# Expert gate and up weights read as eight adjacent rows per partition, in a one-core backbone step

## The diff under test

The gate and up matrices are read with partition p holding inputs 8p to 8p + 7, which are eight adjacent rows of 2 KB in memory, 16 KB in one run; before, they were eight rows of 2 KB that lie 256 KB apart. Both sides of the load are written as two-dimensional. The transposes of the gathered rows take every eighth column, from column k on, where they took columns 128k to 128k + 127. The down matrix is loaded as before.

```diff
-            eg = A["expert_gate"].rearrange("l e (k p) n -> p (l e k) n", p=P)
-            eu = A["expert_up"].rearrange("l e (k p) n -> p (l e k) n", p=P)
+            eg = A["expert_gate"].rearrange("l e (p k) n -> p (l e) k n", p=P)
+            eu = A["expert_up"].rearrange("l e (p k) n -> p (l e) k n", p=P)
             ed = A["expert_down"].rearrange("l e (k p) n -> p (l e k) n", p=P)
...
-                        sp.dma_start(e_w[u][0], eg[:, bass.ds(e * KD, KD), :]).then_inc(gu_in[u], 16)
-                        sp.dma_start(e_w[u][1], eu[:, bass.ds(e * KD, KD), :]).then_inc(gu_in[u], 16)
+                        sp.dma_start(flat(e_w[u][0]), eg[:, bass.ds(e, 1), :, :].rearrange("p e k n -> p (e k n)")).then_inc(gu_in[u], 16)
+                        sp.dma_start(flat(e_w[u][1]), eu[:, bass.ds(e, 1), :, :].rearrange("p e k n -> p (e k n)")).then_inc(gu_in[u], 16)
...
                         for k in range(KD):
-                            m = nc.tensor.transpose(ps[u][:, BT * k:BT * (k + 1)], e_x[u][:, P * k:P * (k + 1)], ident[0:BT, 0:BT])
+                            m = nc.tensor.transpose(ps[u][:, BT * k:BT * (k + 1)], e_x[u].rearrange("t (q k) -> t k q", k=KD)[:, k, :], ident[0:BT, 0:BT])
```

## The program it belongs to

```python
xb = jnp.concatenate([x, jnp.zeros((1, D), x.dtype)], 0)[buf_tok].reshape(nb, MOE_BLOCK, D)
wg, wu, wd = lp['expert_gate'], lp['expert_up'], lp['expert_down']   # (32, 1024, 512) twice, (32, 512, 1024)

def expert_block(args):
    xi, e = args
    return (jax.nn.silu(xi @ wg[e]) * (xi @ wu[e])) @ wd[e]
```

## Baseline

| | |
|---|---|
| median of three runs | 2030.57 us (2029.31 to 2033.3) |
| the profiled execution: time, span | 2031.67 us, 2029.8 us |
| granted TensorE clock, mean of the span | 0.875 |
| busy TensorE, VectorE, ScalarE, GpSimd | 76%, 35%, 27%, 11% |
| packets of all DMA | 168468, 333.98 MB |
| `fm<-in_expert_gate`, `fm<-in_expert_up`: issue to landing, median | 20.2 us, 23.9 us |
| `hT<-in_expert_down`: issue to landing, median | 21.5 us |

### Profiler output for the unedited kernel

One profiled execution on the slowest core, in us unless ns is written; L12 is line 12 of the kernel. 1 busy time (PEld: TensorE's weight loads), 2 busy tenths in 40 slices (PEclk: granted clock), 3 DMA queues, 4 the chain that ended last, 5 costly groups with the idle time before them and its releaser, 6 DMA issues.

```text
span 2029.8 us, 35076 instructions
## 1 busy us (share of the span) xinstructions
PE 1536.5 (76%) x13948; PEld 1019.8 (50%) x13948; DVE 702.8 (35%) x1650; ACT 551.6 (27%) x1345; POOL 222.4 (11%) x385
## 2 busy tenths in 40 slices
PE   4989999799995888899847674377777777777730
PEld 2655674478773777777734333144444334444410
DVE  2000240256554776777745443011111111111124
ACT  3000126655554555565521211010000000000011
POOL 1000000111113322332200001100000000000001
PEclk9999989889997999999968776698888898888875
DMA  9433119000000000000030000899999999999942
GB/s 359 131 128 125 63 43 310 11 1 23 2 2 6 2 2 3 11 3 3 19 146 11 21 11 12 253 382 383 383 385 384 386 386 382 384 384 385 388 167 103
DMA packets 168468, 333.98 MB, mean 165 GB/s; under 512 B 24537, under 2 KB 41177, under 8 KB 168220
## 3 DMA queue, kind: packets, MB, share of 16 engines
q1 hardware_dynamic: 154368, 307.66, 41.9%
q0 software_dynamic: 4720, 14.95, 2.4%
q10 hardware_dynamic: 9264, 9.72, 1.5%
HBM read 302.93 MB, written 29.38 MB: 164 GB/s over the span
## 4 chain that ended last, share of the span: by engine, by line
PE 22%; SPq 16%; DMA 14%; DVE 9%; issue 3%; ACT 2%; POOL 1%; POOLq 0%; DVEq 0%; ACTq 0%
SPq L438 8%; DMA ring<-in_expert_up 7%; SPq L440 5%; PE ps L1049 5%; PE ps L998 4%; DMA fm<-in_expert_up 4%; PE ps L589 2%; PE ps L598 2%; SPq L437 2%; PE ps L804 2%; DMA fm<-expert_rows,gi 1%; PE ps L842 1%; DMA x<-in_x_sample 1%; DVE ring L1756 1%; PE ps L1007 1%
## 5 line engine op out<-in xcount | busy, mean ns | idle before, releaser
L1049 PE MATMUL ps<-ring,vz 128*64 128x256 f32 x1216 | 167.3, 444 | 55.9 <-DMA ring<-in_expert_up 54.8
L513 PE MATMUL ps<-hT,ring 128*128 128x320 f32 x704 | 196.6, 439 | 8.3 <-ACT hT L1251 5.5
L1049 PE MATMUL ps<-fm,vz 128*64 128x256 f32 x1152 | 154.6, 436 | 50.1 <-DMA fm<-in_expert_up 49.0
L513 PEld LDWEIGHTS ps<-hT,ring 128*128 128x128 f32 x704 | 135.1, 193 | 76.4 <-issue 18.7
L1611 ACT ACT_TABLE_LOAD x37 | 47.5, 1283 | 435.0 <-issue 251.1
L1338 ACT COPY ring<-ps 64x256 f32<-64x256 f32 x300 | 109.9, 366 | 191.7 <-PE ps L589 188.0
L1049 PEld LDWEIGHTS ps<-ring,vz 128*64 128x64 f32 x1216 | 102.0, 162 | 115.2 <-issue 76.9
L2165 DVE TENSOR_TENSOR vz<-vz,ps 128x256 f32<-128x256 f32 x37 | 15.6, 421 | 394.8 <-PE ps L1049 394.8
L1049 PEld LDWEIGHTS ps<-fm,vz 128*64 128x64 f32 x1152 | 95.1, 158 | 103.9 <-issue 65.7
L1756 DVE COPY_PREDICATED ring<-tab,ps 128x256 f32<-128x256 int32 x150 | 66.8, 445 | 172.8 <-PE ps L598 172.8
L598 PE MATMUL ps<-ring 128*64 128x64 f32 x2400 | 105.4, 232 | 14.4 <-ACT ring L1338 14.4
(11 more groups left out here) (363 smaller groups left out, 2382.8 us busy)
## 6 DMA issues: line engine op xcount, KB each, us to landing
ring<-in_expert_gate SPq DMA_DIRECT2D x19, 2048.0 KB, 19.8
ring<-in_expert_up SPq DMA_DIRECT2D x19, 2048.0 KB, 24.0
hT<-in_expert_down SPq DMA_DIRECT2D x19, 2048.0 KB, 21.5
fm<-in_expert_gate SPq DMA_DIRECT2D x18, 2048.0 KB, 20.2
fm<-in_expert_up SPq DMA_DIRECT2D x18, 2048.0 KB, 23.9
fm<-in_expert_down SPq DMA_DIRECT2D x18, 2048.0 KB, 21.5
x<-in_ada_w SPq DMA_DIRECT2D x8, 2048.0 KB, 11.2
ring<-in_w_in SPq DMA_DIRECT2D x7, 2048.0 KB, 9.1
```

Source lines behind the costliest of these rows:

```text
L513: m = nc.tensor.matmul(ps[2 * (job % 2) + g][:, 0:HALF], ring[:, u, k, P * ct:P * (ct + 1)], hT[:, k, HALF * g:HALF * (g + 1)], start=k == ...
L1049: m = nc.tensor.matmul(ps[bank][BT * h:BT * (h + 1), 0:256], e_xT[u][:, k, :], w_[:, k, 256 * h:256 * (h + 1)], start=k == 0, stop=k == KD ...
```

## Forecast, written ahead of the run

The prediction took the 645 us expert loop as bound by the DMA engines. It put the saving at 36 us, or 20 if long runs matched 4 KB ones, and took 30: 2031 - 30 = 2001 us, 8 in 10 within 1982-2034.

## Measured

New time over old: 0.9872, so faster.

The changed kernel takes 2005.36 us in the median of four runs (2002.92 to 2008.2), against 2031.58 us for the kernel before beside it: a ratio of 0.9872, 95% interval 0.9855 to 0.9889. That is 26.2 us less; 30 were forecast, and the time lies in the range. The profiled execution has a span of 2004.3 us at a mean granted clock of 0.881 (before 2029.8 us at 0.875).

A forecast was written before the change was run, and what follows sets the result against it.

The forecast's parts named there:

- The loop is bound by the DMA engines: Expert loop, 645 us of the span: DMA engines' share is 1.04 throughout, at 381 GB/s; TensorE waits for up weights.
- The forecast's 17.4 us a block: Expert loop: time of one block, taken as 645 us over 37 blocks.
- The engines spend 9 ns on each run: Gate and up loads: 9 ns a run beside 76 ns per 2 KB; 16 KB runs save 36 us, 4 KB 20.
- TensorE's 15.9 us a block stay under 16.4: Expert loop: TensorE needs 15.9 us a block, below the 16.4 left after the change, so the whole saving counts.
- the strided transposes hide behind the wait for weights: Transposes of the gathered rows: eight weight loads a block add little, hidden behind TensorE's wait for weights.
- The rows' traffic stays as it is: Row transfers in the loop: unchanged, as are the down loads and the other 1385 us.
- 30 us, between 36 and 20: Total saving: 36 us, or 20 if long runs are worth no more than 4 KB ones; 30 was taken.
- The other side: Gate and up loads: long packets get 365 GB/s or hold up gathers; 0.65 us more a block, 2055 us; slower 0.16.
- The strongest rival: SyncE, raised with the experiments: shorter issue saves the time; 2024 to 2031 us with 4 KB runs; no chance given.

## Afterwards

### Why the prediction was right, and where it was not

The forecast was 2001 us and the measured time 2005.36 us: 26 us less than before where 30 were expected. The main cause of the gain is the length of the contiguous runs: with the same rows in the same partitions, but read in runs of 2 KB, the kernel took 2031.09 us (ratio 0.9992 to the kernel before), so that all of the gain was gone; with runs of 4 KB it took 2009.72 us. The gross gain is some 37 us; 11 of them are lost again: by the traces, TensorE, which has less time left to wait, now starts the row gathers at moments at which they meet the long runs, and both take longer.

- *The loop is bound by the DMA engines, so a faster transfer shortens it.* Right. The rate in the loop rose from 384 to 401 GB/s, and a block went from 17.72 to 17.07 us. (The forecast's 17.4 us a block was the loop's length over 37, with the faster first blocks in it.)
- *The engines spend 9 ns on each run beside the time for its bytes, so that 16 KB runs save 0.97 us a block, 36 us in all, and 4 KB runs 0.55 us.* Right in kind and near in size. With half of the gate and up products left out, so that TensorE always waits, a block took 16.72 us, 1.00 us less than before (37 us over 37 blocks). That is 16 engines x 1.00 us over the 1792 runs that a block no longer has, 8.9 ns for a run. With 4 KB runs a block took 17.22 us, 0.50 us less. The packets of the traces say it more directly: in stretches of 1 us in which the engines move packets of one length alone, the rate is 387 GB/s at 2 KB (the kernel before), 410 at 4 KB and 429 at 16 KB (the changed kernel). Over 16 engines these are 84.7, 159.9 and 611.4 ns, so 9.5 ns are saved with each run, from 2 to 4 KB as from 2 to 16 KB. Other loads stood ready in the queue all the while (a load lands 19 to 27 us after its issue and moves for about 5), so it isn't the time of the issue that makes the difference. The 9 ns of the forecast hung on a stretch of 1.5 us at 408 GB/s; the next 1.5 us of the same load read 412, which would have given 10.3 ns, so the closeness is in part luck. The Trainium skill's page "DMA: Bandwidth & Descriptors", section "Why small descriptors are slow (HBM only)", ascribes a fixed overhead of about 3 cycles to each packet; at the 850 MHz that the page gives for the fabric that would be an estimate of 3.5 ns. That there is a fixed time for each packet agrees with the runs here, the size doesn't: 8.9 to 9.5 ns are measured, and that decides.
- *All of it lies on the path, because TensorE's 15.9 us a block stay under 16.4, and the strided transposes hide behind the wait for weights.* This is the step that failed. The eight transposes of a block grew from 0.71 to 1.09 us. With the transposes put back on adjacent columns and the loads left as changed, the kernel took 1997.56 us (ratio 0.9839), 7 us less than the changed kernel by the ratios and 10.7 us less than its like on the same chip (the changed kernel with the down load issued later, 2008.27 us); a block took 16.78 us, almost the engines' own pace. With TensorE freed by half of its gate and up products, the stride made no difference (1992.07 us with it, 1993.07 without). So the stride gives back some 7 to 11 us of about 37, through TensorE.
- *The rows' traffic stays as it is.* This failed with it, and it is how the time is lost. The gathers of the next rows landed 7.2 us after their issue in the kernel before and 9.2 us in the changed one.
- *30 us, between 36 and 20.* The amount was near for a wrong reason. The allowance was made for long runs that might be worth no more than those of 4 KB. They were worth some 37 us; what took 11 us off was TensorE and the gathers.
- *The other side: long packets get less out of memory, or hold up the row gathers.* The first half didn't come, as 16 KB runs moved at 429 GB/s. The second did, at a price below the gain.

How TensorE comes in can be seen in its timeline in the changed kernel (start, busy, line, operation, [idle before, and what ended it]):

```profile
1466.80 7.13 PE L1049 MATMUL ps<-ring,vz 128*64 128x256 f32 x64 [1.07 <-DVE vz L2162]
...
1475.59 3.65 PE L1060 MATMUL ps<-hT,vz 128*64 128x512 f32 x16 [0.70 <-DVE vz L2168]
1479.17 1.09 PE L1039 MATMUL ps<-tab,vz 64*128 64x64 f32 x8
1483.65 9.86 PE L1049 MATMUL ps<-fm,vz 128*64 128x256 f32 x64 [3.38 <-DMA fm<-in_expert_up]
...
1495.18 3.65 PE L1060 MATMUL ps<-fm,vz 128*64 128x512 f32 x16 [0.70 <-DVE vz L2168]
1498.76 1.09 PE L1039 MATMUL ps<-tab,vz 64*128 64x64 f32 x8
1500.92 1.30 PE L1049 MATMUL ps<-ring,vz 128*64 128x256 f32 x10 [1.07 <-DVE vz L2162]
```

A block that didn't wait has its products done in 7.13 us. After a wait of 3.38 us the same 64 products take 9.86 us, as the granted clock is 0.50, the lower level of 1.2 GHz, until 1489.0 us. That block then takes 1500.92 - 1483.65 = 17.27 us, longer than the 16.72 that the engines need, and the next starts without a wait. The 15.9 us of the forecast were counted on a block with 8.8 us of products; after the longer wait a block needs 1.1 us more, and the stride adds 0.38. This pattern holds in a good part of the loop. It isn't the whole of it: from 1534 to 1636 us every block waits about 2.1 us (1.07 for the copy, the rest for the weights) and still takes 16.9 to 17.1 us.

The rest is seen in the rates. A gather is issued right after a block's transposes and moves its rows some 4 to 8 us later, together with the stores of the last results. Whether the weight load that moves at that time is the down load, in runs of 4 KB, or a gate or up load, in runs of 16 KB, hangs on when TensorE was done. In the changed kernel the gather issued at 1364.45 us met gate and up and landed after 9.8 us; the one issued at 1379.38 us, from a block that waited 3.79 us, met the down load and landed after 7.0 us. The six microseconds in which each was served (busy engines, PEclk, DMA share, GB/s):

```profile
1368.00:1374.00 6.00, 4.78 (x42) 2.80 (x40) 0.85 (x2) 0.39 (x1) 0.00 (x0) 1.00 1.03 345
1383.00:1389.00 6.00, 6.00 (x42) 3.56 (x40) 0.00 (x0) 0.38 (x1) 0.00 (x0) 0.68 1.07 392
```

The share stays above 1 in both, as a packet that is held up counts as busy: a 16 KB packet takes 615 ns in the median, and 800 to 950 ns in such a stretch. From 1340 to 1860 us 24 of 31 gathers of the changed kernel landed more than 8 us after their issue, all of those from 1534 to 1636 us among them (9.1 to 9.2 us); with the transposes on adjacent columns 11 of 31 did, with half of the products left out none of 31, and in the kernel before none of 29. Summed over the packets of a block's weight loads, the time above their undisturbed medians (615 ns at 16 KB, 164 at 4 KB) is 0.60 us for each engine in the changed kernel, 0.31 with the transposes on adjacent columns and 0.32 with half of the products left out. The blocks took 17.07, 16.78 and 16.72 us, so this accounts for the difference but for some 0.07 us. It is read from the traces; no run moved the gathers alone, and why they cost more beside long runs stays open.

The strongest rival, that the shorter issue saves the time (0.38 us for an up load where it was 9 us, and a down load that goes out earlier), is excluded for the down load: with it issued as late as before, 3.9 us into the next block's products, the ratio was 0.9874 against 0.9872. With 4 KB runs the issue of an up load still took 3 to 5 us, and 22 us were saved all the same. No run lengthened the issue of the gate and up loads while their runs stayed at 16 KB; against it stand the rates above, which were taken while the engines had loads waiting.

### What to carry to other kernels

Where the DMA engines are full, count the contiguous runs and price them from two transfers of different run length in the same trace; here 1792 fewer runs a block at 9 ns over 16 engines gave 1.0 us a block, and 1.0 us is what the engines gained. Put the order that the long runs force on the data where the other engine has time left, and ask how much it has after the gain, not before: the 0.38 us that were free at 17.7 us a block cost 0.3 us a block at 16.8. Add up TensorE's block at the clock that it gets after its wait. And look at which transfers will meet: an engine that is off the path still sets when the small transfers start, and here it is their meeting with the 16 KB runs that took back 11 of 37 us.

### What the runs showed of the hardware

- A TensorE weight load of 64 partitions x 128 fp32 took 138 ns in the median from adjacent columns, 202 ns at a stride of eight and 213 ns at a stride of two. So the short stride was no cheaper. The Trainium skill's page "SBUF — State Buffer", section "Door 1: The DMA port swizzle (why `[64,N]` ≈ `[32,N]`)", speaks of 16-byte lines and says that one can stride up to four fp32 for free; the stride of two here was not free, and the measurement decides.
- The DMA engines spent 84.7 ns on a run of 2 KB, 159.9 on one of 4 KB and 611.4 on one of 16 KB, which is a fixed 9.5 ns beside the bytes (387, 410 and 429 GB/s over 16 engines).
- A gather of 64 rows of 4 KB landed 7 us after its issue when it met loads in runs of 2 or 4 KB, and 9 to 10 us when it met runs of 16 KB.
- One core's DMA moved 407 GB/s through 500 us of the loop with runs of 16 KB in two of its three weight loads, row gathers and results included, when half of the gate and up products were left out; the changed kernel moved 401. The median issue of a 2 MB load fell from 9 us (1024 runs, behind others) to 0.38 us (128 runs).
